# Loading two weight blocks as float32 on SyncE's queue and casting them on chip

**Profile.** The page is one execution under the profiler, slowest core; times in us unless marked ns, Lnnn a source line. Parts: engine busy times, 40 slices in busy tenths (PEclk is TensorE's granted clock), DMA queues, the critical chain, the costliest instruction groups (busy, mean ns, idle before and its releaser), DMA issues.

```text
span 682.4 us, 7518 instructions; the slowest of 8 cores (674.5 to 682.4 us)
## 1 busy us (share of the span) xinstructions
PE 507.6 (74%) x2498; PEld 241.1 (35%) x2498; DVE 474.0 (69%) x449; ACT 385.2 (56%) x382; POOL 72.1 (11%) x108
## 2 busy tenths in 40 slices
PE   1223999998947948957967866966966944999994
PEld 0122545543513513523523422422422411444441
DVE  1112799870589789589689689689689686476555
ACT  2214666437777777786785895795795760122111
POOL 3002133121100110000000000000000000010000
PEclk9996999999979978878877979879879885999998
DMA  8999973024232219313311412312200296167432
GB/s 148 184 208 257 203 177 32 0 39 45 18 30 22 50 17 153 56 16 30 56 15 17 69 16 27 59 15 28 50 1 0 81 226 188 53 225 215 155 116 100
DMA packets 55014, 57.98 MB, mean 85 GB/s; under 512 B 40128, under 2 KB 40128, under 8 KB 54976
## 3 DMA queue, kind: packets, MB, share of 16 engines
q0 software_dynamic: 43888, 22.29, 27.5%
q1 hardware_dynamic: 11088, 35.21, 15.2%
HBM read 67.71 MB, written 12.06 MB: 117 GB/s over the span
## 4 chain that ended last, share of the span: by engine, by line
PE 43%; DVE 19%; issue 12%; ACT 11%; DMA 11%; another core or an unknown queue 2%; DVEq 0%; ACTq 0%; POOL 0%; POOLq 0%
PE ps L786 14%; PE ps L742 13%; PE ps L721 7%; DVE xc L481 6%; DMA adaW<-ada_w 6%; DVE ti L494 5%; DMA xmT<-w_out 5%; PE ps L772 4%; ACT ti L368 3%; DVE ps L536 3%; ACT tr L368 2%; ACT sp L347 2%; PE ps L799 2%; DVE ti L500 2%
## 5 line engine op out<-in xcount | busy, mean ns | idle before, releaser
L742 PE MATMUL ps<-xmT,wr 128*128 128x512 bf16 x768 | 205.9, 427 | 45.6 <-DVE xc L481 38.8
L742 PEld LDWEIGHTS ps<-xmT,wr 128*128 128x128 bf16 x768 | 81.1, 107 | 160.2 <-issue 92.3
L481 DVE SCALAR_TENSOR_TENSOR xc<-ps,par,xc 128x770 f32<-128x770 f32 x72 | 72.8, 1019 | 21.0 <-ACT xc L322 15.6
L772 PE MATMUL ps<-xcb,wg 128*128 128x512 bf16 (+1 forms) x160 | 43.6, 372 | 46.1 <-DVE xcb L488 24.4
L368 ACT ACTIVATE tr<-ps,der 128x1024 f32<-128x1024 f32 (+1 forms) x48 | 41.1, 899 | 47.8 <-DVE ti L500 38.7
L731 PE MATMUL ps<-xmT,wr 128*128 128x388 bf16 x384 | 64.9, 327 | 0.0
L531 DVE TENSOR_TENSOR gub<-gub,sp 128x1024 f32<-128x1024 f32 x16 | 19.6, 1226 | 62.9 <-ACT sp L347 62.9
L786 PE MATMUL ps<-W,V 128*128 128x512 bf16 x256 | 59.3, 379 | 0.2 <-DVE tr L688 0.2
L240 POOL DMA_DIRECT2D wr<-w_in x32 | 28.2, 881 | 294.6 <-PE ps L742 247.1
L721 PE MATMUL ps<-W,xmT 128*128 128x512 bf16 x256 | 57.7, 384 | 1.1 <-DVE Bt L588 0.7
L786 PE MATMUL ps<-xmT 128*128 128x512 bf16 x160 | 41.9, 394 | 19.0 <-DMA xmT<-w_out 19.0
(11 more groups left out here) (90 smaller groups left out, 687.0 us busy)
## 6 DMA issues: line engine op xcount, KB each, us to landing
xin<-x SPq DMA_DIRECT2D x16, 512.0 KB, 11.6
wr<-w_in POOLq DMA_DIRECT2D x32, 256.0 KB, 4.5
out<-tr SPq DMA_DIRECT2D x16, 512.0 KB, 3.0
adaW<-ada_w POOLq DMA_DIRECT2D x3, 2048.0 KB, 36.4
gub<-x SPq DMA_DIRECT2D x8, 512.0 KB, 4.7
a<-x SPq DMA_DIRECT2D x8, 512.0 KB, 5.0
yspill<-ystg SPq DMA_DIRECT2D x6, 512.0 KB, 2.6
xmT<-yspill SPq DMA_DIRECT2D x5, 512.0 KB, 15.1
```

The lines of the kernel that those rows point to most:

```text
L481: e.scalar_tensor_tensor(out=xcp, in0=src[:, :, tp:tp + 385], scalar=par[:, P_CW + h * 4 + tp:P_CW + h * 4 + tp + 1], in1=xcp, op0=ALU.mul ...
L742: m = e.matmul(pslice(c + b * 512, 512), lhsT=wr[:, slot * 1024 + k * 128:slot * 1024 + (k + 1) * 128], rhs=xmT[:, k * XP + o:k * XP + o + ...
L772: m = e.matmul(pslice(c + q0 - c0, q1 - q0), lhsT=wg2[:, wo:wo + 128], rhs=xcb[:, q0:q1], start=True, stop=True)
```

**Timings so far.**

| quantity | value |
|---|---|
| time, three runs | 700.77 us median (684.92 to 702.67) |
| profiled execution, its own time | 683.97 us |
| profiled execution, span of the slowest core | 682.4 us (cores 674.5 to 682.4) |
| busy share of the span | TensorE 74%, VectorE 69%, ScalarE 56%, GpSimd 11% |
| casting queue (software), whole span | 22.29 MB written, 27.5% of 16 DMA engines |
| plain queue (hardware), whole span | 35.21 MB, 15.2% of 16 DMA engines |
| chain that ended last | TensorE 43%, VectorE 19%, ScalarE 11%, DMA 11% |
| of it, load of `ada_w` into `adaW` | 6% |

**Task.**

```python
def project(h, shift, scale, norm_g, w_in):
    hn = rmsnorm(h, norm_g) * (1.0 + scale) + shift
    return hn @ w_in
...
sh_x, sc_x, g_x = ada_mod(c[:, None, :], ada_w[layer], ada_b[layer])   # silu(c) @ ada_w + ada_b, split in 3
sh_c, sc_c, g_c = ada_mod(c_ctx[None, None, :], ada_w[layer], ada_b[layer])
zc = project(ctx, sh_c, sc_c, norm_g[layer], w_in[layer][:, :ctx_cols])  # 256 context rows
y_c, hf_c, hb_c = rglru_bidir(short_conv(zc, ...), zeros, zeros, *lru_p)
zx = project(x, sh_x, sc_x, norm_g[layer], w_in[layer])                  # 2048 x 1024 @ 1024 x 5120
xa_x, ga_x, u_x, v_x, gb_x = split_proj(zx)
y_l, _, _ = rglru_bidir(short_conv(xa_x, ...), hf_c, hb_c, *lru_p)       # two scans over the sequence
y_s = chunk_sgu(gelu(u_x), gelu(v_x), ...)                               # layernorm of v, mix in chunks of 128
x_new = x + g_x * mixer_out(y_l, ga_x, y_s, gb_x, w_out[layer])
return rmsnorm(x_new, final_g)
```

**Modification.**

`ada_w`'s shift and scale columns (8 MB as float32) and the v weights (4 MB) are loaded as float32 in pieces on SyncE's queue, into memory that is not yet in use. VectorE casts the eight modulation pieces into `xmT`'s memory and two of four v pieces; ScalarE casts the other two. The small parameters, lambda first, move from behind tile 3 to behind tile 5, which is behind the v weights. `ada_w`'s gate columns still go through GpSimd's casting queue. The orders of ScalarE, VectorE and TensorE change at the start.

```diff
+        adaf = [adaW[:, :].bitcast(F32), V[:, :].bitcast(F32)]
+        adab = xmT[:, 0:16384]
+        wvf = adaW[:, :].bitcast(F32)
...
+        def load_ada(e, sl, c):
+            o = sl * 1024 + c * 256
+            e.dma_start(out=k3(adaf[sl], 1024)[:, :, c * 256:(c + 1) * 256], in_=adawv[:, :, o:o + 256]).then_inc(d_ada[4 * sl + c], 16)
+
+        def load_wv(e, c):
+            e.dma_start(out=k3(wvf, 1024)[:, 2 * c:2 * c + 2, :], in_=winv[:, 2 * c:2 * c + 2, 3072:4096]).then_inc(d_wv[c], 16)
...
             for t in range(18):                      # sync_program
+                if t == 0:
+                    for c in range(4):
+                        load_ada(e, 0, c)
+                if t == 2:
+                    for c in range(4):
+                        load_ada(e, 1, c)
+                if t == 4:
+                    e.wait_ge(v_ac, 4)
+                    for c in range(4):
+                        load_wv(e, c)
...
-                if t == 4:
-                    e.wait_ge(d_ada[1], 16)
...
-                if t == 3:
+                if t == 5:
                     e.dma_start(out=par[:, P_LAM:P_LAM + 16], in_=lamT_d[:, :]).then_inc(d_lam, 16)
...
+                if t == 7:
                     e.dma_start(out=sbrep, in_=sbrep_d[:, :]).then_inc(d_sb, 16)
...
-            for sl in range(2):                      # pool_program
-                e.dma_start(out=k3(adaW[:], 2048)[:, :, sl * 1024:(sl + 1) * 1024], in_=adawv[:, :, sl * 1024:(sl + 1) * 1024]).then_inc(d_ada[sl], 16)
-            e.dma_start(out=k3(W16[:], 1024), in_=winv[:, :, 3072:4096]).then_inc(d_wv, 16)
-            load_slice(e, 0, 0, d_rx)
...
             e.dma_start(out=wsTb[:], in_=wsT_d[:, :]).then_inc(d_ws, 16)
+            load_slice(e, 0, 0, d_rx)
             load_slice(e, 1, 2048, d_ru)
-            e.wait_ge(p_mod, 1)
...
+            e.wait_ge(v_wc, 2)
+            e.wait_ge(a_wc, 2)
...
+        def act_wc(e, c):
+            e.wait_ge(d_wv[c], 16)
+            e.activation(out=W16[:, c * 2048:(c + 1) * 2048], in_=wvf[:, c * 2048:(c + 1) * 2048], func=AF.Copy).then_inc(a_wc)
...
             act_xm(e, 0)                             # act_program, still behind the wait for d_lam
+            for c in (1, 3):
+                act_wc(e, c)
             for g in range(9):
-                if g >= 2:
+                if g == 0:
+                    act_xm(e, 1)
+                if g >= 3:
                     act_v(e, 2 * g - 3)
...
                 if g <= 6:
                     act_sq(e, 2 * g + 4)
                     act_sq(e, 2 * g + 5)
-                if g <= 7:
+                if g == 1:
+                    act_v(e, 0)
+                    act_v(e, 1)
+                if 1 <= g <= 7:
                     act_xm(e, g + 1)
-                if g >= 1:
+                if g >= 2:
                     act_v(e, 2 * g - 2)
...
+        def dve_ac(e, c):
+            e.wait_ge(d_ada[c], 16)
+            o = (c // 4) * 1024 + (c % 4) * 256
+            e.tensor_copy(out=k3(adab, 2048)[:, :, o:o + 256], in_=k3(adaf[c // 4], 1024)[:, :, (c % 4) * 256:(c % 4 + 1) * 256]).then_inc(v_ac)
+
+        def dve_wc(e, c):
+            e.wait_ge(d_wv[c], 16)
+            e.tensor_copy(out=W16[:, c * 2048:(c + 1) * 2048], in_=wvf[:, c * 2048:(c + 1) * 2048]).then_inc(v_wc)
...
+            for c in range(8):                       # dve_program
+                dve_ac(e, c)
+                if c == 5:
+                    for t in range(2):
+                        dve_ms(e, t)
+                        dve_xs(e, t)
...
             dve_xm(e, 0)
+            for c in (0, 2):
+                dve_wc(e, c)
             for g in range(9):
+                if g == 0:
+                    dve_xm(e, 1)
...
             for fc in range(16):                     # pe_program
-                if fc % 8 == 0:
-                    e.wait_ge(d_ada[fc // 8], 16)
+                if fc == 12:
+                    pe_tr(e, 0)
+                if fc % 2 == 0:
+                    e.wait_ge(v_ac, fc // 2 + 1)
...
-            e.wait_ge(d_wv, 16)
+            e.wait_ge(v_wc, 2)
+            e.wait_ge(a_wc, 2)
             e.wait_ge(v_mod, 2)
             for g in range(1, 9):
-                if g <= 7:
+                if 2 <= g <= 7:
                     pe_tr(e, g + 1)
                 pe_v(e, 2 * g - 2)
                 pe_v(e, 2 * g - 1)
+                if g == 1:
+                    pe_tr(e, 2)
```

More of the change, by code:

```diff
@@ L126, in build_nc @@
         d_xin = [sem("d_xin%d" % i) for i in range(6)]
-        d_ada = [sem("d_ada%d" % i) for i in range(3)]
-        d_wv, d_ws, d_rx, d_ru, d_rgb, d_rga = [sem(n) for n in ("d_wv", "d_ws", "d_rx", "d_ru", "d_rgb", "d_rga")]
+        d_ada = [sem("d_ada%d" % i) for i in range(9)]
+        d_ws, d_rx, d_ru, d_rgb, d_rga = [sem(n) for n in ("d_ws", "d_rx", "d_ru", "d_rgb", "d_rga")]
+        d_wv = [sem("d_wv%d" % i) for i in range(4)]
+        v_ac, v_wc, a_wc = sem("v_ac"), sem("v_wc"), sem("a_wc")
         d_wg = [sem("d_wg%d" % i) for i in range(2)]
@@ L255, in pool_program @@
             e.memset(der[:, Q_NEGH:Q_NEGH + 1], -0.5).then_inc(g_negh)
+            e.wait_ge(g_negh, 1)
+            for t in range(4):
+                pool_rstd(e, t)
+            e.wait_ge(p_mod, 1)
             xm3 = k3(xmT[:], XP)
@@ L259, in pool_program @@
             e.memset(xm3[:, :, X0 + T:XP], 0.0).then_inc(g_pad)
-            e.wait_ge(g_negh, 1)
-            for t in range(6):
+            for t in range(4, 6):
                 pool_rstd(e, t)
             e.dma_start(out=wsTb[:], in_=wsT_d[:, :]).then_inc(d_ws, 16)
+            load_slice(e, 0, 0, d_rx)
             load_slice(e, 1, 2048, d_ru)
-            e.wait_ge(p_mod, 1)
-            e.dma_start(out=k3(adaW[:, 0:8192], 1024), in_=adawv[:, :, 2048:3072]).then_inc(d_ada[2], 16)
+            e.wait_ge(v_wc, 2)
+            e.wait_ge(a_wc, 2)
+            e.dma_start(out=k3(adaW[:, 0:8192], 1024), in_=adawv[:, :, 2048:3072]).then_inc(d_ada[8], 16)
             for g in range(1, 9):
@@ L598, in dve_program @@
             modps = ps[:, 7 * 512:7 * 512 + 32].rearrange("p (f v) -> p f v", v=2)
-            for t in range(4):
+            for c in range(8):
[4 more added lines that the diff above has]
+                        dve_xs(e, t)
+            for t in range(2, 4):
                 dve_ms(e, t)
                 dve_xs(e, t)
[L602 to L607, removed]
             e.wait_ge(p_mod, 1)
@@ L622, in dve_program @@
                     dve_vhat(e, 2 * g - 4)
+                if g == 2:
+                    e.wait_ge(a_sp, 1)
+                    e.tensor_scalar(out=der[:, Q_CL:Q_CL + 16], in0=der[:, Q_SP:Q_SP + 16], scalar1=-8.0, scalar2=None, op0=ALU.mult).then_inc(v_cst)
+                    e.tensor_scalar(out=der[:, Q_CH:Q_CH + 16], in0=der[:, Q_SP:Q_SP + 16], scalar1=-4.0, scalar2=None, op0=ALU.mult).then_inc(v_cst)
+                    e.wait_ge(d_gbias, 32)
+                    e.tensor_scalar(out=der[:, Q_HBA:Q_HBA + 16], in0=par[:, P_BA:P_BA + 16], scalar1=0.5, scalar2=None, op0=ALU.mult).then_inc(v_cst)
+                    e.tensor_scalar(out=der[:, Q_HBX:Q_HBX + 16], in0=par[:, P_BX:P_BX + 16], scalar1=0.5, scalar2=None, op0=ALU.mult).then_inc(v_cst)
                 if g == 4:
@@ L802, in pe_program @@
         def pe_program(e):
+            e.wait_ge(a_cs, 1)
             e.wait_ge(g_ident, 1)
-            pe_tr(e, 0)
-            e.wait_ge(a_cs, 1)
             for fc in range(16):
-                if fc % 8 == 0:
-                    e.wait_ge(d_ada[fc // 8], 16)
+                if fc == 12:
+                    pe_tr(e, 0)
+                if fc % 2 == 0:
+                    e.wait_ge(v_ac, fc // 2 + 1)
                 for k in range(8):
-                    i = e.matmul(ps[:, 7 * 512 + fc * 2:7 * 512 + fc * 2 + 2], lhsT=adaW[:, k * 2048 + fc * 128:k * 2048 + (fc + 1) * 128],
+                    i = e.matmul(ps[:, 7 * 512 + fc * 2:7 * 512 + fc * 2 + 2], lhsT=adab[:, k * 2048 + fc * 128:k * 2048 + (fc + 1) * 128],
                                  rhs=csbf[:, 2 * k:2 * k + 2], start=(k == 0), stop=(k == 7), skip_group_check=True)
@@ L834, in pe_program @@
             c = pe_free(e, "gx", 0, 0)
-            e.wait_ge(d_ada[2], 16)
+            e.wait_ge(d_ada[8], 16)
             e.wait_ge(v_csb, 8)
```

**Estimate beforehand.** Loading was taken to bound the kernel up to its first v matmul. v would start near 60, seven us earlier; a 13.4 us gap (was 9.66) leaves the second pair some 4 us earlier: from 684 to 680 us, range 670 to 696.

**Effect.** Run time went up by 1.0%.

The changed kernel is slower: ratio 1.0104 to the kernel before, 95% interval 1.0057 to 1.0151 (688.77 to 694.3 us against 683.56 to 685.07). The sign is surer than the size: two of the four times are 688.77 and 688.94, which alone would make 1.0066, and two are 693.82 and 694.3. Some executions have cores at a lower granted clock and take some per cent longer, as the profiled one of the changed kernel did (713.57 us, cores 2 to 5 at 0.858 to 0.868 against 0.898 to 0.923), so all times and medians here are from executions and cores without that, and its rows are read on core 1, from which the rows of before come too.

The account below looks back on a forecast made before the run.

Parts of the forecast that it names:

- its landing at 50 us: Lambda, loaded behind the v weights and two more tiles, arrives at about 50 us; ScalarE waits for it before its first modulation.
- 9.8 us: Lambda to first v matmul: table load 1.28, modulation 1.94, small functions 0.7, two casts 4.0, next modulation 1.9; v near 60.
- 15 MB at 320 GB/s: Start of the load queue: bytes up to lambda at the hardware queue's rate if alone, giving about 50 us.
- The forecast gap between the first two v pairs: Start of the v block: ScalarE's four squares and both gelus delay the second pair's transposes; 13.4 us, before 9.66.
- priced at nearly 4 us: New order around the first v pair: first to second pair takes 13.4 us where it was 9.66.
- loads a fifth faster: Loads at the start: float32 bytes stay, queue at 320 instead of 270 GB/s, gain perhaps a fifth; v weights there at about 46.
- The way to slower: Loads at the start: modulation pieces in 1 KB rows move at only 200 GB/s, lambda lands near 65, kernel about 695 us.

**Why the prediction was wrong.**

**Main cause.** The change slows the kernel by 1.04% (0.57 to 1.51%) because it puts the load of lambda, a parameter of 8 KB, behind the v weights in one queue, while ScalarE's program still waits for lambda ahead of its first modulated pair. In the trace of the changed kernel lambda lands at 57.7 us; ScalarE has then stood 15.2 us and TensorE 22.3. With lambda's load alone moved to the front, the second pair of tiles of the v block (the second v pair) started at 76.9 us instead of 84.8 and one run took 681.92 us, where the kernel before took 685.07 to 686.13; with the transfers untouched and only the wait moved, it was 76.9 and 682.88 us. In the kernel before, lambda moved late and nothing else made it slower by 0.65% (0.44 to 0.86%).

**The mechanism was named, its size was not.** The prediction said that ScalarE would wait for lambda behind 15 MB, put its landing at 50 us and called the kernel 4 us faster. It landed at 57.7. From there to the first v matmul the prediction counted 9.8 us and 9.9 passed, so v started at 67.6 where 60 was forecast. The failed step is the landing: 15 MB at 320 GB/s from 2.5 us on make 49.4 us, 8.3 too few, and both factors were off. The rate: the queue moved 158 GB/s in the first 10 us and 281 to 321 in the next 30; that is 10.5 MB by 40 us where 12 were counted on, 4.6 us at 320 GB/s, less 0.2 for ten us at 327. The bytes: 16.2 MB had gone through by lambda's landing, 3.9 us more. Of these, 2.3 us are a slip of units: the prediction's 15 MB are of 2^20 bytes, 15.7 MB as the trace counts. The other 0.5 MB, 1.6 us, must have been issued behind lambda, since no more than 15.8 MB stood ahead of it.

The 320 GB/s came from the share of time in which the engines were busy in the kernel before. It leaves out a start in which they are not (a share of 0.61 in the first 10 us here); why they moved only 281 and 292 GB/s from 20 to 40 us, at a share of 0.99 and 1.02, stays open. The Trainium skill, page "DMA: Bandwidth & Descriptors", section "Specifications", gives about 358 GB/s as the limit of HBM for one core. The best of these stretches of 10 us, 327, lies below it; single slices of 1.5 us read up to 382 (core 7).

**The forecast gap between the first two v pairs was too small.** The prediction counted 13.4 us for it, from ScalarE's squares and gelus; measured were 15.3 us on core 1 and 16.6 between the medians, where the first v pair ran partly at the lower clock (8.6 to 9.7 us for its 32 matmuls on three of the four cores compared, 7.07 on core 1). On core 1 ScalarE was not what held: its modulation of the second pair waited 0.7 us for transposes that stood behind the first v pair. The prediction left out VectorE: its scaling of tiles 6 and 7 stands behind its half of the second pair's modulation, so TensorE waited 3.2 us for it, and its next transposes, at a granted clock of 0.55 from 79.6 to 83.1 us, took 3.4 us instead of 1.9. Landing and gap together, 7.6 and 1.9 us, make the 9.4 by which the second pair (82.9 on core 1) missed its forecast (73.5). The change's order (the second pair's transposes behind the first v pair, where they had stood ahead of it) was priced at nearly 4 us. With the wait in place it cost the second pair nothing: with the old order put back alone it stayed at 84.8, and one run took 689.5 us. With lambda's load in front as well, putting the old order back moved the end of the first stage from 144.7 to 142.8 us, half of that price; the kernel then took 0.9936 of the time before (0.9916 to 0.9955), against 0.995 in the one run with the new order.

**The float32 loads gain a little.** The prediction had loads a fifth faster, and v weights there at about 46 us. With lambda's load in front the last piece of the v weights was there at 56.5 us (core 5), and at 55.4 with the old order too, where the casting transfer had it at 63.3 (core 1). Of those 7 to 8 us most is given back on ScalarE, where behind that piece come its cast and the next modulation (1.9 each) and, in the old order, the squares of tiles 4 and 5 (1.25 each): 6.3 us. In the kernel before, these squares were done while the v weights were still coming:

```profile
53.72 1.06 ACT L400 ACTIVATE ystg<-xin 128x1024 bf16<-128x1024 f32 x1 [5.04 <-DMA xin<-x]
...
56.41 1.06 ACT L400 ACTIVATE ystg<-xin 128x1024 bf16<-128x1024 f32 x1 [1.54 <-DMA xin<-x]
```

So with lambda in front and the old order the first stage ended only 0.6 us earlier than before. The whole of that kernel was 0.64% faster, some 4 us. The rest lies behind the first stage: from there to the end the median core took 535.5 us in the kernel before (534.8 with lambda late) and 532.3 to 533.7 in the five kernels with the float32 loads. The cores of one run spread by up to 8 us in this, and the reason was not traced.

**The way to slower was close.** The prediction gave it as modulation weights at only 200 GB/s and lambda near 65 us. From 10 us up to lambda's landing no stretch of 10 us was that slow (281 GB/s at least), yet 57.7 us were enough, because what was forecast at 50 had only 4 us to spare.

**What to carry to other kernels.**

When large loads go to the front of a queue, list what now stands behind them, and look in every engine's program for a wait on it: a few KB that are needed only much later can hold an engine that works in order. Move such a wait behind the work that doesn't need it, or load the small thing first; each alone gave back 7.4 to 7.5 of the 8.8 us at the end of the first stage here. A rate for a queue that starts from nothing is read from stretches of its start, not from the share of time in which its engines were busy elsewhere, and the bytes are counted in the unit of the rate.

**What was not expected of the hardware.**

The same 8 KB took 2.4 us (core 5) from issue to landing at the head of the queue and 18.9 us behind the weights. The Trainium skill, page "DMA: Bandwidth & Descriptors", section "Queues, rings and completion order", says that each DMA engine takes a queue's descriptors in ring order; the two landings agree with it. In the kernel before they took 18.8 us too, behind four tiles and beside the casting queue, but from an issue at 5.2 us: ScalarE waited 0.98 us for them. What counts is when a load lands, not how long it takes.

In the changed kernel the same 32 matmuls of the first v pair took 7.07 us (core 1) and 8.61 to 9.66 us (cores 0, 6 and 7), after TensorE had waited for ScalarE for 21 to 23 us on all of them. From 60 to 70 us the granted clock reads 1.00 on core 1 and 0.50 to 0.67 on the others. The 16 transposes just ahead took 3.62 to 3.65 us on all four, against 1.91 behind the first v pair, so the 1.00 is not borne out there; core 1 was at full pace only by its v matmuls. Why it was there sooner stays open. So the start of a stage behind a long wait can't be priced from one core's rows.
